# Prompt attention by pairs of heads in the array's halves, and the compression's blocks as the stationary operand

### What does this kernel compute?

```python
def nsa_compress(kraw, w1, b1, w2):
    B, L = kraw.shape[0], kraw.shape[1]
    nch = L // CMP_STRIDE                 # stride 16, block 32
    ch = kraw[:, :nch * CMP_STRIDE].reshape(B, nch, CMP_STRIDE, NSA_KV_HEADS, NSA_DK)
    h_lo = jnp.einsum('bclkd,ldh->bckh', ch, w1[:CMP_STRIDE])
    h_hi = jnp.einsum('bclkd,ldh->bckh', ch, w1[CMP_STRIDE:])
    h = jax.nn.gelu(h_lo[:, :-1] + h_hi[:, 1:] + b1)
    return jnp.einsum('bckh,hd->bckd', h, w2)

# nsa_attend, for one block of queries
p_c = masked_softmax(jnp.einsum('bqkgd,bckd->bkgqc', qi, kcb), cmp_end[None, :] <= t[:, None], -1)
o_c = jnp.einsum('bkgqc,bckd->bqkgd', p_c.astype(vcb.dtype), vcb)
p_s = masked_softmax(jnp.einsum('bqkgd,bkqnld->bkgqnl', qi, ks_g), m_s, (-2, -1))
o_s = jnp.einsum('bkgqnl,bkqnld->bqkgd', p_s.astype(vs_g.dtype), vs_g)
p_w = masked_softmax(jnp.einsum('bqkgd,bwkd->bkgqw', qi, kwi), m_w, -1)
o_w = jnp.einsum('bkgqw,bwkd->bqkgd', p_w.astype(vwi.dtype), vwi)
return gi[..., 0:1] * o_c + gi[..., 1:2] * o_s + gi[..., 2:3] * o_w
```

### What was edited?

In `finish`, ScalarE first copies the blocks' inputs into `XW`, ordered by position in the block. Each of these inputs (64 rows by 30 columns) is then stationary and the weights stream 128 columns; keys and values, even and odd positions, sit in four column tiles, and the two heads of a pair in the two row halves, so each position pair uses eight array tiles. The four partial sums are copied to `X` and joined by four matmuls with a matrix of ones in `join`. The pieces start two chunks later than before. In `nsa_prompt` a unit now holds two heads: 16 units instead of 32. The two heads' scores are issued in turn from the two row halves, the value products in turn into the two halves of the output rows, and each vector instruction covers both heads. The transposes stay one by one. Scores have one buffer instead of two.

```diff
--- before.py
+++ after.py
@@ -810,6 +810,8 @@
     nc, d, ps, sb, sem, link = g.nc, g.d, g.ps, g.sb, g.sem, g.link
     ident, cst, vcol = g.ident, g.cst, g.vcol
     y, pair = rw[3], rw[4]
@@ -822,6 +824,9 @@
         w2 = sb(st, "w2", [P, 2, 64])
         hid = sb(st, "hid", [P, 2, 2, 2, NCB])
         t8 = sb(st, "t8", [P, 3, 8])
+        X = sb(st, "X", [P, 2, P])
+        XW = rw[1][:, :, :].rearrange("p m t -> p (m t)")[:, 0:128 * NCB].rearrange("p (k l c) -> p k l c", k=2, l=32)
+        join = sb(st, "join", [P, 2, 2 * NCB])
         s_in, s_vt, s_vn, s_sg, s_gt, s_cmp, s_hid, s_kv = (sem(n) for n in (
             "cmp_weights_in", "values_turned", "values_copied", "gates_ready", "gates_turned", "cmp_sums", "cmp_hidden",
             "cmp_rows"))
@@ -855,15 +860,18 @@
                     mm.then_inc(s_mm, 1)
                 def compress(n):
-                    kv = n // 4
                     pe.wait_ge(s_in, 32)
-                    for l in range(8 * (n % 4), 8 * (n % 4) + 8):
-                        for h in range(2):
-                            rows = slice(64 * h, 64 * h + 64)
-                            mm = pe.matmul(ps[:, 4 + 2 * kv + h, 0:2 * NCB], w1[rows, kv, l, :],
-                                           uT[rows, C_KC + 2 * kv:C_KC + 2 * kv + 2, l:l + 16 * (NCB - 1) + 1:16],
-                                           start=(l == 0), stop=(l == 31))
-                    if n % 4 == 3:
+                    pe.wait_ge(s_sg, 2)
+                    for l in range(4 * n, 4 * n + 4, 2):
+                        for kv in range(2):
+                            for odd in range(2):
+                                a = 32 * (2 * kv + odd)
+                                for h in range(2):
+                                    rows = slice(64 * h, 64 * h + 64)
+                                    mm = pe.matmul(ps[a:a + 2 * NCB, 4 + h, 0:P],
+                                                   XW[rows, kv, l + odd, :], w1[rows, kv, l + odd, :],
+                                                   start=(l == 0), stop=(l == 30), tile_position=(64 * h, a))
+                    if n == 7:
                         mm.then_inc(s_cmp, 1)
                 def mean(m):
@@ -887,10 +895,15 @@
                         read_out(m)
                     if 1 <= m <= 8:
                         mean(m - 1)
-                    if m < 8:
-                        compress(m)
                     if m >= 2:
+                        compress(m - 2)
                         variance(m - 2)
+                pe.wait_ge(s_sg, 3)
+                for h in range(2):
+                    for kv in range(2):
+                        mm = pe.matmul(ps[:, 6 + h, kv * 2 * NCB:(kv + 1) * 2 * NCB], X[:, h, :], join[:, kv, :],
+                                       start=True, stop=True)
+                mm.then_inc(s_cmp, 1)
                 pe.wait_ge(s_add, 8)
                 pe.wait_ge(s_sg, 1)
                 for t in range(2):
@@ -914,6 +927,14 @@
             @block.scalar
             def _(act):
                 act.activation(uT[0:48, C_GL, :], uT[0:48, C_GL, :], ACT.Sigmoid).then_inc(s_sg, 1)
+                for kv in range(2):
+                    for p in range(2):
+                        src = uT[:, C_KC + 2 * kv + p, 0:TP]
+                        for half in range(2):
+                            ins = act.activation(
+                                XW[:, kv, 16 * half:16 * half + 16, p * NCB:(p + 1) * NCB],
+                                src[:, 16 * half:16 * half + 16 * NCB].rearrange("q (c l) -> q l c", l=16), ACT.Copy)
+                ins.then_inc(s_sg, 1)
                 for n in range(2):
                     act.wait_ge(s_vt, n + 1)
                     act.activation(vnat[:, n, :, :].rearrange("p t c -> p (t c)"), ps[:, 2 + n, :], ACT.Copy
@@ -929,10 +950,9 @@
                                    ).then_inc(s_sd, 1)
                 def hidden(kv):
-                    act.wait_ge(s_cmp, kv + 1)
                     for h in range(2):
                         act.activation(hid[:, kv, h, :, :],
-                                       ps[:, 4 + 2 * kv + h, 0:2 * NCB].rearrange("p (a c) -> p a c", a=2),
+                                       ps[:, 6 + h, kv * 2 * NCB:(kv + 1) * 2 * NCB].rearrange("p (a c) -> p a c", a=2),
                                        ACT.Gelu_apprx_tanh, bias=vcol("b1", kv)).then_inc(s_hid, 1)
                 squares(0)
@@ -940,6 +960,12 @@
                     squares(m)
                     deviation(m - 1)
                 deviation(7)
+                act.wait_ge(s_cmp, 1)
+                for h in range(2):
+                    for a in range(0, P, 32):
+                        ins = act.activation(X[a:a + 2 * NCB, h, :], ps[a:a + 2 * NCB, 4 + h, 0:P], ACT.Copy)
+                ins.then_inc(s_sg, 1)
+                act.wait_ge(s_cmp, 2)
                 hidden(0)
                 hidden(1)
@@ -963,6 +989,10 @@
                                                        ALU.add, ALU.add))
                     dve.tensor_tensor(cat[:, m, :], y[:, m, :], gg[:, m, :], ALU.mult)
+                dve.memset(X[:, :, :], 0.0)
+                for kv in range(2):
+                    a = 64 * kv
+                    dve.tensor_tensor(join[:, kv, :], ident[:, a:a + 2 * NCB], ident[:, a + 32:a + 32 + 2 * NCB], ALU.add)
                 link(dve, dve.memset(Q, 0.0))
                 for m in range(11):
                     if m < 8:
@@ -990,59 +1020,75 @@
 def nsa_prompt(g, uT, cat, small, ahead):
     nc, ps, sb, sem, link = g.nc, g.ps, g.sb, g.sem, g.link
     ident, cst = g.ident, g.cst
     vnat, gates, kcb, vcb = small
     with ExitStack() as st:
         gates_p = sb(st, "gates_p", [P, 2, 48])
-        S = sb(st, "S", [P, 3, 3, TP])
-        mx, nm, sm, gr = (sb(st, n, [P, 3, 3]) for n in ("mx", "nm", "sm", "gr"))
-        pT = sb(st, "pT", [P, 2, 5, P])
-        units = [(p, gq, t, h) for p in range(2) for gq in range(4) for t in range(2) for h in range(2)]
+        S = sb(st, "S", [P, 3, 4, TP])
+        C = sb(st, "C", [P, 3, 2, NCB])
+        mx, nm, sm, gr = (sb(st, n, [P, 3, 6]) for n in ("mx", "nm", "sm", "gr"))
+        pT = sb(st, "pT", [P, 2, 2, 4 * P])
+        pC = uT[0:NCB, :, :].rearrange("p c t -> p (c t)")[:, 6144:6656].rearrange("p (b t) -> p b t", b=2)
+        units = [(p, gq, t) for p in range(2) for gq in range(4) for t in range(2)]
         N = len(units)
         s_sc, s_m, s_nm, s_ex, s_p, s_tr, s_pt, s_pv, s_o = (sem(n) for n in (
             "scores", "masked", "maxima", "exps", "weights", "turned", "turned_copied", "products", "taken"))
+        halves = [slice(0, 64), slice(64, P)]
         with nc.Block() as block:
             block.sync(ahead)
             @block.tensor
             def _(pe):
                 def scores(u):
-                    p, gq, t, h = units[u]
-                    rows = slice(64 * h, 64 * h + 64)
+                    p, gq, t = units[u]
                     w = (t + 1) * P
-                    q = uT[rows, C_Q + 4 * p + gq, t * P:(t + 1) * P]
-                    if u >= 2:
-                        pe.wait_ge(s_m, u - 1)
-                    pe.matmul(ps[:, h, 0:w], q, uT[rows, C_KS + p, 0:w], start=True, stop=True)
-                    pe.matmul(ps[:, h, TP:TP + w], q, uT[rows, C_KW + p, 0:w], start=True, stop=True)
-                    pe.matmul(ps[:, 2 + h, 0:NCB], q, kcb[rows, p, :], start=True, stop=True).then_inc(s_sc, 1)
+                    if u >= 1:
+                        pe.wait_ge(s_m, u)
+                    for n, c0 in enumerate((C_KS, C_KW)):
+                        for h, rows in enumerate(halves):
+                            pe.matmul(ps[:, h, n * TP:n * TP + w], uT[rows, C_Q + 4 * p + gq, t * P:(t + 1) * P],
+                                      uT[rows, c0 + p, 0:w], start=True, stop=True)
+                    for h, rows in enumerate(halves):
+                        mm = pe.matmul(ps[:, 2 + h, 0:NCB], uT[rows, C_Q + 4 * p + gq, t * P:(t + 1) * P],
+                                       kcb[rows, p, :], start=True, stop=True)
+                    mm.then_inc(s_sc, 1)
                 def turn(u):
                     t = units[u][2]
                     pe.wait_ge(s_p, u + 1)
                     if u >= 1:
                         pe.wait_ge(s_pt, u)
+                    for h in range(2):
+                        for n in range(2):
+                            for kt in range(t + 1):
+                                k = n * (t + 1) + kt
+                                pe.transpose(ps[:, 4 + h, k * P:(k + 1) * P],
+                                             S[:, u % 3, 2 * h + n, kt * P:(kt + 1) * P], ident)
+                    for h in range(2):
+                        mm = pe.transpose(ps[0:NCB, 6, h * P:(h + 1) * P], C[:, u % 3, h, :], ident)
+                    mm.then_inc(s_tr, 1)
+                def pv(u):
+                    p, gq, t = units[u]
```

(92 more changed lines are left out.)

### What does the profiler show before the change?

The page is one execution under the profiler, slowest core; times in us unless marked ns, Lnnn a source line. Parts: engine busy times, 40 slices in busy tenths (PEclk is TensorE's granted clock), DMA queues, the critical chain, the costliest instruction groups (busy, mean ns, idle before and its releaser), DMA issues. The chain is left out here.

```text
span 3177.6 us, 49147 instructions
## 1 busy us (share of the span) xinstructions
PE 2901.9 (91%) x19974; PEld 2282.1 (72%) x19974; DVE 831.3 (26%) x2604; ACT 333.8 (11%) x870; POOL 524.6 (17%) x590
## 2 busy tenths in 40 slices
PE   8999988888999966998999999999999999977777
PEld 7886887766644445786899999998888888633333
DVE  2124665537300030102152652001111111122212
ACT  1012100015300010102012111000000000000000
POOL 0000000000000021000000000113333333366664
PEclk9999998857699978998999999999999999988777
DMA  5443330015056376434468878989999999999997
GB/s 204 146 145 119 134 127 1 12 48 187 27 162 201 114 254 200 169 159 182 154 211 288 280 277 296 336 324 414 414 414 414 415 414 410 362 338 368 360 346 277
DMA packets 184631, 770.75 MB, mean 243 GB/s; under 512 B 20721, under 2 KB 52082, under 8 KB 138258
## 3 DMA queue, kind: packets, MB, share of 16 engines
q1 hardware_dynamic: 90146, 473.67, 40.7%
q0 software_dynamic: 78480, 285.25, 23.6%
q10 hardware_dynamic: 15840, 9.44, 1.1%
HBM read 758.81 MB, written 17.85 MB: 244 GB/s over the span
## 5 line engine op out<-in xcount | busy, mean ns | idle before, releaser
L2118 POOL DMA_INDIRECT tail<-in_peer_v,rows x528 | 496.8, 941 | 1431.5 <-DVE rows L2382 756.0
L2158 PEld LDWEIGHTS ps<-xT,ring 128*128 128x128 f32 x4096 | 483.3, 190 | 54.0 <-issue 54.0
L2158 PE MATMUL ps<-xT,ring 128*128 128x136 f32 x4096 | 504.0, 281 | 0.2 <-issue 0.2
L2131 PE MATMUL ps<-xT,ring 128*128 128x128 f32 x4096 | 463.0, 276 | 4.4 <-issue 4.2
L2131 PEld LDWEIGHTS ps<-xT,ring 128*128 128x128 f32 x4096 | 461.1, 193 | 6.1 <-issue 6.1
L2204 PE MATMUL ps<-tail,W 128*32 128x512 f32 x2112 | 312.7, 723 | 58.4 <-DMA tail<-in_peer_v,rows 48.8
L1218 PE MATMUL ps<-pages,head 128*128 128x512 f32 x512 | 225.5, 596 | 0.8 <-PEq L1006 0.8
L2204 PEld LDWEIGHTS ps<-tail,W 128*32 128x32 f32 x2112 | 63.7, 124 | 221.0 <-issue 134.5
L2408 DVE TENSOR_SCALAR hot<-ps,con 128x512 f32<-128x512 f32 x66 | 49.5, 751 | 549.5 <-PE ps L2172 287.7
L2412 DVE SCALAR_TENSOR_TENSOR junk<-con,jT,ps 128x128 f32<-128x128 f32 x264 | 76.2, 344 | 426.4 <-PE ps L2185 286.3
L1218 PEld LDWEIGHTS ps<-pages,head 128*128 128x128 f32 x512 | 95.4, 190 | 119.7 <-issue 119.7
(11 more groups left out here) (508 smaller groups left out, 2958.3 us busy)
## 6 DMA issues: line engine op xcount, KB each, us to landing
ring<-in_peer_u SPq DMA_DIRECT2D x256, 1024.0 KB
ring_in<-in_w_in SPq DMA_DIRECT2D x48, 1024.0 KB
pages<-in_k_pages SPq DMA_DIRECT2D x128, 384.0 KB, 3.7
head<-in_w_out SPq DMA_DIRECT2D x16, 1024.0 KB
ring<-in_peer_wq SPq DMA_DIRECT2D x16, 1024.0 KB
tail<-in_peer_v,rows POOLq DMA_INDIRECT x528
o_win<-in_win SPq DMA_DIRECT2D x2, 4088.0 KB
vpages<-in_slc_v SPq DMA_DIRECT2D x56, 128.0 KB, 3.5
```

Source lines behind the costliest of these rows:

```text
L2118: pool.indirect_dma_start(out=bufs[u % BUFS][:, c, :], out_offset=None, in_=table, in_offset=bass.IndirectOffsetOnAxis(ap=rows[:, t:t + 1] ...
L2131: mm = pe.matmul(ps[:, k, 0:P], ring[:, k, c * P:(c + 1) * P], hf[:, c, 0:P], start=(c == 0), stop=(c == KC - 1))
L2158: mm = pe.matmul(ps[:, j % 2, 0:TB], ring[:, k, c * P:(c + 1) * P], hf[:, c, P:T], start=(c == 0), stop=(c == KC - 1))
```

### How long did it take before?

| | us |
|---|---|
| median of 3 runs | 3170.9 (3167.92 to 3177.75) |
| profiled execution, its time | 3179.31 |
| profiled execution, its span | 3177.6 |

### What was predicted before the run?

The prediction took TensorE to bound both the compression and the prompt attention. It summed 3170.9 - 18 - 36 to about 3117 us, with a range of 3095 to 3143 us.

### Did it help?

Change in run time: -2.8%.

| | before | after |
|---|---|---|
| median of 8 runs, us | 3170.32 (3164.82 to 3180.45) | 3083.05 (3069.52 to 3092.42) |
| profiled execution's span, us | 3177.6 | 3078.8 |

The ratio is 0.972, with a 95% interval of 0.970 to 0.974: the kernel is 87 us faster.

The account below looks back on a forecast made before the run.

Parts of the forecast that it names:

- 36 us for the attention: Prompt attention: scores and value products of two heads run together, so halved; waits and hand-overs halve; about 36 us off.
- 18 us for the compression: Compression stage: net gain of about 18 us of its 71, from pieces in eight tiles side by side.
- of 134 us I take off about 36, to 98: Prompt attention: scores and value products halved, transposes keep their work, waits and hand-overs halve; 134 us falls to 98.
- the main value products, 41.1 us: Prompt attention: value products cost 41.1 us by record durations, and were to be halved with the scores.
- could give a little more: Prompt attention: a higher granted clock could bring a little more than the 36 us; no size given.
- a clock of 0.50 throughout: Prompt attention: even with the granted clock at 0.50 throughout, the stage stays near 100 us.
- The floor: Prompt attention: the other engines limit the stage to no less than 65 to 80 us.
- forecast 19: Compression: eight tiles side by side bring a piece from 3.62 to about 1.2 us, so 8 x 2.4 = 19 us leave.
- a few: Compression: some read-outs and means now fit ahead of the weights' arrival, worth a few us.
- 3 us for the join: Compression's end: the join with its copies adds about 3 us behind the last piece.
- VectorE's chain of chunks: Compression's end: VectorE's tail then binds, its reciprocal alone taking 1.79 us for each of eight chunks.
- The way to a slower kernel: Sample stage behind the attention: clock kept at 0.50 some 75 us more, about 3190 us; slower given 0.02.

### Why the time came out below the range

The direction and the places held: both stages were bound by TensorE, neighbouring array tiles work at once, and the time saved reached the end of the kernel (3170.3 to 3083.1 us). The two parts do not help each other: the attention's change alone saved 63.5 us, the compression's alone 25.6. What failed is the size of two terms of the sum, 36 us for the attention and 18 us for the compression, where the stages lost 60 and 28.

**The main cause of the speedup is the attention, from 133.7 to 73.6 us.** With units of two heads but no two neighbours in different halves of the array it took 101.5 us, so the wider, fewer units are worth 32 us and the work side by side 28 us.

**Attention, the mis-sized step: "of 134 us I take off about 36, to 98".** The forecast halved scores and value products, left the transposes and said that hand-overs halve. Two things were wrong with the size.
- The 36 us are less than the halving gives. The forecast read only the main value products, 41.1 us. By the same durations the scores took 59.0 us (25.6, 21.5 and 11.9 below) and the products with the compressed branch 59.1 us (41.1 and 18.0), so half of both is 59 us. The groups overlap, as they add up to 154 us where TensorE was busy for 127; scaled by that, the half is 49 us, an estimate. With 49 to 59 us the sum would have been 3094 to 3104 us.

```profile
L1018 PE MATMUL ps<-head 64*128 64x128 f32 (+1 forms) x64 | 25.6, 495 | 6.0 <-PEq L830 5.9
L1019 PE MATMUL ps<-head 64*128 64x128 f32 (+1 forms) x64 | 21.5, 428 | 0.0
L1045 PE MATMUL ps<-pT,vcb 15*64 15x128 f32 x64 | 18.0, 372 | 0.0
L1020 PE MATMUL ps<-kcb,head 64*128 64x15 f32 x64 | 11.9, 262 | 0.0
```

- The clock was given no term; the forecast said only that a higher one "could give a little more". The table takes it apart. A pair of units is two heads and all 256 queries, and the stage has eight. Its time before is that of the one pair that ran wholly at full clock (768 to 780 us). The rest is what the stage took beyond eight such pairs, its start and end among it. The time at half clock is an estimate from the stage's length and its mean clock (0.66, 0.85, 0.86).

| attention, us | stage | a pair at full clock | eight pairs | the rest | at half clock |
|---|---|---|---|---|---|
| before | 133.7 | 11.95 | 95.6 | 38.1 | 91 |
| wider units, nothing side by side | 101.5 | 10.58 | 84.6 | 16.9 | 30 |
| after | 73.6 | 7.57 | 60.6 | 13.0 | 21 |

At full clock the wider units give 11 us and the work side by side 24 us, together 35. The other 25 of the 60 us are the rest, nearly all of it half clock before the change: 91 us in which a pair took 19.8 us in place of 11.95 cost 36 of the 38 us (an estimate). Of these 25 us, 21 came with the wider units. That the 35 us lie so near the forecast's 36 is luck, as those did not come from a pace at any clock.

The forecast's remark that a clock of 0.50 throughout would still leave the stage near 100 us was not tried, as the new form rose to the full clock in every run: 12 to 18 us into the stage, and 29 us into it with nothing side by side. After the change it fell back once, for 7 us.

**The floor was rightly placed, but not expected to be reached.** The forecast put the other engines' floor at 65 to 80 us, from ScalarE's 64.5 and VectorE's 80.7 us of work before, and that is where the stage is: 73.6 us with ScalarE busy for 58.9 and VectorE for 58.6, and TensorE waiting 10 us for VectorE. That VectorE is so far under its former 80.7 us is owed in part to the wide instructions: when they were split by head, its busy time rose to 70.0 us and the stage to 85.5. The Trainium skill, TensorEngine Tiling (Array Packing), section Performance Considerations, says that tiling speeds up TensorE but not the emptying of PSUM, which may then become the bottleneck. The trace agrees in part: what binds now is the whole work of ScalarE and VectorE between the matmuls, the copies out of PSUM among it (ScalarE's took 22.7 us by their durations, the exponentials 28.2 and more).

**Compression: the tiles were sized right, the order was not.** A piece was forecast at 1.2 us and took 1.10 instead of 3.62. With the old pieces at their new place the stage took 60.7 us, and with the tiles 42.9, so the tiles are worth 17.8 us (forecast 19), with a mean clock that went from 0.50 to 0.58. Starting two chunks later, which lets read-outs and means run in the wait for the weights, brought the stage from 70.7 to 60.7 us: 10 us, where the forecast had "a few". The forecast then took off 3 us for the join, and that cost does not exist: VectorE's chain of chunks, which the forecast rightly expected to bind at the end, reads the results at 688 us, after the join and the second layer are done at 685.

**The way to a slower kernel did not come.** The first part of the sample stage behind the attention ran at full clock as before: 264.2 us at 1.00, against 264.1.

**What stays open** is why TensorE is at half clock for about two thirds of the stage with 32 narrow units. Before the change these were its first 18 us, its last 66, and 3 to 4 us in two of the pairs between. It is not the stage ahead: with the compression's change alone the attention still took 132.2 us at a mean of 0.68, now with the half clock in its first 54 us and more, and then for some 3 us or more in each pair. It is not idling either: TensorE was busy for 65.0 of the last 66 us. All five kernels with 16 wide units and wide vector instructions had means of 0.85 to 0.90, among them the one with nothing side by side, so the higher clock came with the wider units, with or without the tiles; what in the narrow ones holds it down was not tried.

### What carries over to other kernels?

When a change both widens the units of work and lets them run side by side, price the two apart, as the time of one unit at a fixed granted clock, read from the spacing of one repeated instruction. Look up the clock of that very stretch: before the change one pair took 12.0 us at 1.00, but the pair ahead of it 13.5 us, at a mean of 0.87. Here the work side by side was worth 24 us, the wider units 11 us, and less time at half clock most of the other 25. Where an engine waits for a load, see which independent work the new order lets run in that wait: 10 us came from moving the pieces two chunks, without any tile. Wide vector instructions over both heads are part of such a change, for once TensorE is relieved, VectorE's and ScalarE's instructions set the pace.

### What did the runs show of the hardware?

- Neighbouring array tiles of 64 rows by 32 columns worked at once. With eight of them in use, 32 records of 128 streamed columns took 1.10 us at 1.2 GHz, 34 ns each. Before the change, also at 1.2 GHz, four transposes of 128 columns, one after the other, took 0.90 us from the first start to the next instruction's (803.59 to 804.49 us), 0.22 us each; by this estimate six or seven of the tiles' records ran at a time. The Trainium skill, TensorEngine Tiling (Array Packing), section Tiling Modes, says that different tiles can load weights and multiply in parallel; the trace agrees.
- The order of issue decided how much ran at once. With the same matmuls and units, a pair took 7.6 us at full clock with the heads in turn and 10.6 us with other work between them; the attention took 73.6 us in turn, 88.7 with one head's scores or products ahead of the other's, and 101.5 with nothing side by side.
- The granted clock can stay at 0.50 while TensorE is busy nearly all the time: 65.0 of 66 us in the last part of the attention before the change, and 53.2 of 54 us in its first part with the compression's change alone. In both kernels it was the less busy part of the stage that had the higher clock (44.3 of 48 us at 0.91, 59.6 of 66.2 us at 0.85). That the busy share is high at half clock is natural, as the same work takes longer; that it did not raise the clock was not expected. A full share does not keep the clock down either: with wide units and nothing side by side TensorE was busy for all of 57 us at a mean of 0.99.

```profile
718.00:775.00 57.00, 57.00 (x383) 45.28 (x382) 38.07 (x104) 39.43 (x165) 0.00 (x0) 0.99 0.35 103
```

The two starts of the first item, in the kernel before:

```profile
803.59 1.11 PE L1030 MATMUL ps<-con,S 128*128 128x128 f32 x4
804.49 0.42 PE L1031 MATMUL ps<-con,S 128*15 128x128 f32 x1
```
